# The feed-forward input projections take high and low tokens as one moving operand of 512 columns, and the first hidden piece is split before the last block ends

### What does this kernel compute?

```
...
def swiglu_ffn(x, w1, w3, w2):
    return (jax.nn.silu(x @ w1) * (x @ w3)) @ w2
...
        ff = conv_ffn(x, ffn_in[l], ffn_conv_w[l], ffn_conv_b[l], ffn_out[l])
        x = layer_norm(DEEPNORM_ALPHA * x + ff, ln_ffn_g[l], ln_ffn_b[l])
...
        y = swiglu_ffn(x, w1[l], w3[l], w2[l])
        x = layer_norm_2(DEEPNORM_ALPHA_2 * x + y, ln_g[l, 2], ln_b[l, 2])
...
```

### Which lines change?

The tokens' high and low parts become two halves of one buffer `act_hl`. In the input stages of both networks a new block kind `D` issues two matmuls where there were three: the high weight with 512 columns (high tokens, then low tokens) into a whole PSUM bank, and the low weight with the 256 high columns into the first half of it. A gate or up result so occupies four banks instead of two, in two halves that have to be added: ScalarE copies the second half to SBUF (`save_half`), VectorE adds the first half from PSUM to it (`whole`), and the convolution, the silu and the product read the sum. In the last block the first piece of `hid` is split before VectorE waits for the up half, and TensorE starts the output stage with waits of its own for the PSUM banks that it takes over.

```diff
+D_BLOCK = [("D", s * P, P, 0, s * UNIT) for s in range(CB)]
...
-        act_h = place("act_h", A0, [P, DC, T], F32R)
-        act_l = place("act_l", A0 + 16 * KB, [P, DC, T], F32R)
+        act_hl = place("act_hl", A0, [P, 2, DC, T], F32R)
+        act_h, act_l = act_hl[:, 0, :, :], act_hl[:, 1, :, :]
...
+        f_g = place("f_g", Y1 + 24 * KB, [P, CB, T])
...
+        half_saved = sem("half_saved")
...
-            def ffn(name, conv, ahead, following):
+            def ffn(ahead, following):
 
                 per = {"unit": 8, "silu": 1, **{f"slot{s}": 32 for s in range(4)}}
+
+                def save_half(dst, bank, done):
+
+                    act.wait_ge(unit_done, done)
+                    x = ps[:, bank:bank + 2048].rearrange("p (s two t) -> p s two t", s=CB, two=2)
+                    act.activation(dst[:, :, :], x[:, :, 1, :], ACT.Copy).then_inc(half_saved, 1)
+
                 with act.Fori(0, FB) as i, w.loop(i, 0, FB, per):
-                    hi(6)
+                    begun = w.now("unit") - 4
+                    hi(4)
+                    save_half(f_g, 0, begun + 4)
+                    hi(2)
                     n = w.at("silu")
-                    if conv:
-                        act.wait_ge(conv_done, n + 1)
-                        act.activation(f_a[:, :, :], f_a[:, :, :], ACT.Silu).then_inc(silu_done, 1)
-                    else:
-                        act.wait_ge(unit_done, BASE[name] + 8 * i + 4)
-                        act.wait_ge(silu_used, n + 1)
-                        act.activation(f_a[:, :, :], pair(0).rearrange("p (s t) -> p s t", s=4),
-                                       ACT.Silu).then_inc(silu_done, 1)
+                    act.wait_ge(conv_done, n + 1)
+                    act.activation(f_a[:, :, :], f_a[:, :, :], ACT.Silu).then_inc(silu_done, 1)
                     hi(2)
+                    save_half(f_b, 2048, begun + 8)
...
+                            if kind == "D":
+                                o = ps[:, bank + at:bank + at + 2 * T]
+                                pe.matmul(o, whi[:, slot, k, c:c + P], hi[:, :, kc, :], start=first, stop=False,
+                                          skip_group_check=True)
+                                ins = pe.matmul(o[:, 0:T], wlo[:, slot, k, c:c + P], hi[:, 0, kc, :], start=False, stop=stop,
+                                                skip_group_check=True)
+                                continue
...
-            def ffn(conv, first_of):
+            def ffn(first_of):
                 def gate_up(turning=None):
-                    if conv:
-                        pe.wait_ge(conv_done, w.now("conv") + 1)
-                    else:
-                        pe.wait_ge(silu_done, w.now("silu"))
+                    pe.wait_ge(conv_done, w.now("conv") + 1)
                     w.at("conv")
-                    w.at("silu")
-                    products(F_BLOCK, 4, act_h, act_l, 0, first_of=first_of, turning=turning)
+                    products(D_BLOCK, 4, act_hl, None, 0, first_of=first_of, turning=turning)
                     pe.wait_ge(silu_used, w.at("used"))
-                    products(F_BLOCK, 4, act_h, act_l, 1024)
+                    products(D_BLOCK, 4, act_hl, None, 2048)
 
                 gate_up((first_of, EARLY))
-                per = {"unit": 8, "conv": 1, "silu": 1, "used": 1}
+                per = {"unit": 8, "conv": 1, "used": 1}
                 with pe.Fori(1, FB) as i, w.loop(i, 1, FB - 1, per):
                     gate_up()
-                w.at("used")
 
                 def piece(fresh, last, parity):
                     pe.wait_ge(hidden_ready, w.at("hidden"))
                     for cb in range(NB):
+                        if fresh and cb == 0:
+                            pe.wait_ge(conv_done, w.now("conv") + 1)
+                        elif fresh and cb == 2:
+                            pe.wait_ge(silu_used, w.at("used"))
                         products(T_BLOCK, 1, f_h[parity], f_l[parity], cb * 1024, fresh=fresh, last=last)
...
-                w.at("conv")
                 w.at("used")
-                per = {"unit": 8, "silu": 1, "used": 1, "rounded": 8}
-                if conv:
-                    per |= {"conv": 1, "step": 7}
-                with dve.Fori(0, FB) as i, w.loop(i, 0, FB, per):
+                per = {"unit": 8, "conv": 1, "silu": 1, "used": 1, "rounded": 8, "half": 2, "step": 9 if conv else 1}
+
+                def whole(dst, side, bank):
+
+                    dve.wait_ge(half_saved, w.at("half"))
+                    x = ps[:, bank:bank + 2048].rearrange("p (s two t) -> p s two t", s=CB, two=2)
+                    return tt(dst[:, :, :], x[:, :, 0, :], side[:, :, :], ALU.add)
+
+                def gate_up(i, between=None):
                     w.at("unit", 8)
                     u = w.now("unit")
+                    four_of = (lambda at: slice(4 * i + at, 4 * i + at + 4)) if isinstance(i, int) else (
+                        lambda at: bass.ds(i * 4 + at, 4))
                     lo(3)
+                    dve.wait_ge(unit_done, u - 4)
                     if conv:
-                        dve.wait_ge(unit_done, u - 4)
-                        gate = four(ps[:, 0:1024])
+                        link(whole(f_g, f_g, 0))
 
                         def tap(name):
                             t, r = ROW_AT[name]
-                            return pcol[:, t, bass.ds(i * 4 + r, 4)]
-
-                        link(tt(f_a[:, :, :], gate, wide(tap("cw2"), T), ALU.mult))
+                            return pcol[:, t, four_of(r)]
+
+                        link(tt(f_a[:, :, :], f_g[:, :, :], wide(tap("cw2"), T), ALU.mult))
                         for j, s in ((1, 1), (0, 2)):
-                            link(tt(f_b[:, :, 0:T - s], gate[:, :, 0:T - s], wide(tap(f"cw{j}"), T - s), ALU.mult))
+                            link(tt(f_b[:, :, 0:T - s], f_g[:, :, 0:T - s], wide(tap(f"cw{j}"), T - s), ALU.mult))
                             link(tt(f_a[:, :, s:T], f_a[:, :, s:T], f_b[:, :, 0:T - s], ALU.add))
                             lo(1)
                         link(copy(st[:, 16:17], ident[:, 0:1]))
@@ -1597,18 +1617,22 @@
                         tt(f_a[:, :, :], f_a[:, :, :], wide(tap("cb"), T), ALU.add).then_inc(conv_done, 1)
                         dve.wait_ge(conv_done, w.at("conv"))
                     else:
+                        whole(f_a, f_g, 0).then_inc(conv_done, 1)
+                        dve.wait_ge(conv_done, w.at("conv"))
                         lo(2)
+                    if between:
+                        between()
                     lo(2)
                     dve.wait_ge(unit_done, u)
+                    link(whole(f_b, f_b, 2048))
                     dve.wait_ge(silu_done, w.at("silu"))
-                    dve.tensor_tensor(hid[:, bass.ds(i * 4, 4), :], f_a[:, :, :], four(ps[:, 1024:2048]),
-                                      ALU.mult).then_inc(silu_used, 1)
+                    dve.tensor_tensor(hid[:, four_of(0), :], f_a[:, :, :], f_b[:, :, :], ALU.mult).then_inc(silu_used, 1)
                     lo(1)
                     dve.wait_ge(silu_used, w.at("used"))
 
                 def piece(k, parity, first):
-                    w.at("unit", 4)
                     if not first:
+                        w.at("unit", 4)
                         dve.wait_ge(unit_done, w.now("unit") - 8)
                     src = hid[:, k, :] if isinstance(k, slice) else hid[:, bass.ds(k, 4), :]
                     dve.tensor_copy(f_h[parity][:, :, :], src).then_inc(dve_step, 1)
@@ -1617,8 +1641,11 @@
                                       ).then_inc(hidden_ready, 1)
                     w.at("hidden")
 
-                piece(slice(0, 4), 0, True)
+                with dve.Fori(0, FB - 1) as i, w.loop(i, 0, FB - 1, per):
+                    gate_up(i)
+                gate_up(FB - 1, lambda: piece(slice(0, 4), 0, True))
                 piece(slice(4, 8), 1, True)
+                w.at("unit", 8)
```

### Where does the old version spend its time?

How to read it: one execution, slowest core, us unless ns; L and a number is a source line. 1 busy time by engine, 2 the same in 40 slices (tenths; PEclk the granted TensorE clock), 3 DMA queues, 4 the chain that set the end, 5 groups by cost and what they waited for, 6 DMA issues and landing times.

```text
span 3601.1 us, 53083 instructions
## 1 busy us (share of the span) xinstructions
PE 3408.1 (95%) x23337; PEld 3177.7 (88%) x23337; DVE 1987.3 (55%) x1537; ACT 1307.2 (36%) x831; POOL 0.2 (0%) x4
## 2 busy tenths in 40 slices
PE   7999999989969999999999989899999999999998
PEld 7898899989768999998879878688997899999786
DVE  6446556637657556564564775675445544444455
ACT  3223354433323444433333333233332344344332
POOL 0000000000000000000000000000000000000000
PEclk9999999999989999999989999899999999999999
DMA  8634454648634555555536444365445455555553
GB/s 246 167 117 163 158 184 172 226 169 298 223 105 152 186 177 184 183 179 175 196 131 210 143 147 172 134 216 170 168 169 177 154 185 183 179 186 180 171 197 128
DMA packets 343244, 635.80 MB, mean 177 GB/s; under 512 B 45976, under 2 KB 51780, under 8 KB 341060
## 3 DMA queue, kind: packets, MB, share of 16 engines
q1 hardware_dynamic: 313792, 587.50, 48.8%
q10 hardware_dynamic: 29316, 46.25, 3.8%
HBM read 618.51 MB, written 15.20 MB: 176 GB/s over the span
## 4 chain that ended last, share of the span: by engine, by line
PE 90%; DVE 6%; ACT 1%; DMA 1%; ACTq 1%; issue 1%; DVEq 0%
PE ps L831 53%; PE ps L836 32%; PE ps L867 4%; PE ps L871 2%; DVE wlo L1187 1%; DVE l_a L1230 1%; ACTq L533 1%; DVE tok L1342 1%; DVE tok L1347 0%; DMA wraw<-in_w_in 0%; DVE l_b L1230 0%; ACT whi L530 0%; DMA bias_x<-in_ln_b 0%; ACT n_pt L545 0%; DVE bst L1316 0%
## 5 line engine op out<-in xcount | busy, mean ns | idle before, releaser
L1187 DVE TENSOR_TENSOR wlo<-wraw,whi 128x2048 fp32r<-128x2048 f32 x556 | 1268.0, 2291 | 1038.2 <-ACT whi L530 1028.7
L530 ACT ACTIVATE whi<-wraw 128x2048 fp32r<-128x2048 f32 x556 | 1056.2, 1912 | 1649.9 <-PE ps L831 933.9
L831 PE MATMUL ps<-act_h,whi 128*128 128x256 f32 x4992 | 1427.8, 286 | 16.5 <-DVE wlo L1187 16.5
L831 PE MATMUL ps<-act_l,whi 128*128 128x256 f32 x4992 | 1419.8, 284 | 0.0
L831 PE MATMUL ps<-act_h,wlo 128*128 128x256 f32 x4992 | 1419.4, 284 | 0.0
L831 PEld LDWEIGHTS ps<-act_h,whi 128*128 128x128 f32 x4992 | 965.9, 193 | 20.8 <-issue 10.1
L831 PEld LDWEIGHTS ps<-act_l,whi 128*128 128x128 f32 x4992 | 966.2, 194 | 0.3
L831 PEld LDWEIGHTS ps<-act_h,wlo 128*128 128x128 f32 x4992 | 965.5, 193 | 0.0
L836 PE MATMUL ps<-whi,f_h 128*128 128x512 f32 x704 | 276.1, 392 | 12.4 <-DVE f_l L1616 12.4
L836 PE MATMUL ps<-whi,f_l 128*128 128x512 f32 x704 | 275.8, 392 | 0.0
L836 PE MATMUL ps<-wlo,f_h 128*128 128x512 f32 x704 | 275.5, 391 | 0.0
(11 more groups left out here) (273 smaller groups left out, 2467.5 us busy)
## 6 DMA issues: line engine op xcount, KB each, us to landing
wraw<-in_w_in SPq DMA_DIRECT2D x152, 1024.0 KB, 5.4
wraw<-in_w SPq DMA_DIRECT2D x132, 1024.0 KB, 5.1
wraw<-in_ffn_in SPq DMA_DIRECT2D x88, 1024.0 KB, 5.1
wraw<-in_ffn_out SPq DMA_DIRECT2D x44, 1024.0 KB, 5.1
wraw<-in_w_branch SPq DMA_DIRECT2D x16, 1024.0 KB, 5.1
wraw<-in_w_mix_out SPq DMA_DIRECT2D x16, 1024.0 KB, 5.2
wraw<-in_w_out SPq DMA_DIRECT2D x16, 1024.0 KB, 5.5
wraw<-in_xk SPq DMA_DIRECT2D x16, 1024.0 KB, 5.0
```

What stands on the lines that cost most here:

```text
L530: act.activation(whi[:, slot], wraw[:, slot], ACT.Copy).then_inc(hi_done, 1)
L831: ins = pe.matmul(o, wk, x, start=first and n == 0, stop=stop and n == 2, skip_group_check=True)
L1187: dve.tensor_tensor(wlo[:, slot], wraw[:, slot], whi[:, slot].bitcast(F32), ALU.subtract).then_inc(lo_done, 1)
```

### How long did it take before?

| What | Value |
|---|---|
| time, median of 3 runs | 3605.07 us (3598.89 to 3608.86) |
| the profiled execution's own time | 3602.85 us |
| its span in the trace | 3601.1 us |
| TensorE matmul busy | 3408.1 us, 95% |
| weight loads busy (overlap the matmuls) | 3177.7 us, 88% |
| VectorE busy | 1987.3 us, 55% |
| ScalarE busy | 1307.2 us, 36% |
| mean granted TensorE clock | 0.968 of full speed |
| DMA | 635.80 MB, mean 177 GB/s |
| chain that ended last | PE 90%, DVE 6%, ACT 1%, DMA 1% |

### What did the forecast say?

The prediction took TensorE, never stopping at full clock in the input stages, as the bound, with other engines hidden. 3605 us less 38 for wider matmuls and 16 for the early split gave 3551 us, 8 times in 10 between 3540 and 3572.

### Faster or slower?

The kernel now needs 1.4% less time.

The changed kernel takes 3552.47 us (median of 4 runs, 3552.18 to 3553.78) against 3604.99 us (4 runs, 3598.89 to 3608.86): a ratio of 0.9861, 95% interval 0.9848 to 0.9874, or 52.5 us less. The forecast was 3551 us.

The account below looks back on a forecast made before the run.

Parts of the forecast that it names:

- Three matmuls of 256 columns become one of 512 and one of 256: Both feed-forward input stages: a group goes from 360 to 346.5 ns, 13.5 ns less for each of 2816, 38 us less.
- the case in which they stream as two matmuls: Input stages: the operand of two runs is streamed as two matmuls, only the 16 us remain, 3589 us; no chance of its own.
- The added copies and sums stay off the path: Each half block: ScalarE copy of 1.03 us and VectorE sum of about 1.22 us fit into over 10 us of slack.
- The way to slower: At each of 22 blocks TensorE waits about 3 us and loses 2 us by clock: 110 us, 3661 us; chance of slower 0.03.
- Splitting the first piece ahead: Start of both output stages: removes the 12.4 us wait for f_l and about 2 us of low clock per stage, together 16 us.
- Sum 54 us: Whole kernel: 38 us from the input stages and 16 us from the early split, taken from 3605 us, give 3551 us.

### Why was the prediction right?

The main cause is that two thirds of the input stages' matmul columns now move in matmuls of twice the width. With the new layout, copies, sums and early split all kept and only the 512-column matmul issued as two of 256, the kernel took 3584.62 us against 3552.47, and its pace went back to 120 ns per matmul, as before the change. In the changed kernel a pair takes 346.6 ns where three took 360. Measured between rows of unchanged code on either side of each network, this is worth 37.1 of the 54.9 us that the two networks gained; the other 17.8 us came with the early split of the first hidden piece. The whole kernel went from 3604.99 to 3552.47 us, 52.5 us less.

- *Three matmuls of 256 columns become one of 512 and one of 256, 13.5 ns less for each of 2816 groups, 38 us.* Right, in size too: 13.4 ns by the full windows, 37.1 us between the rows of unchanged code. The paces came from two stages of the kernel before, 120 ns from the input stage and 226.5 ns from the output stage, whose weights were the tokens and whose moving operand was one run of memory. They held for weights and an operand of another kind, and the two runs 16 KB apart cost nothing: the case in which they stream as two matmuls, put at 3589 us, did not occur, and the kernel that issues them as two took 3584.62 us.
- The Trainium skill, page "TensorE: Matmul & The Clock Gate", section "Back-to-back issue gap", gives N / 2.4 + 2.5 ns for N columns as the gap of an isolated matmul at full clock. By it, 109.2 and 215.8 ns, the change would be estimated to gain 2.6 ns a group, 7 us; the traces here show 120 and 226.5 ns, and the measurement decides. The section also says that in a stream of loads and matmuls both set the spacing. The trace agrees that columns alone don't: with the 512 columns issued as four matmuls of 128, matmuls followed each other at 112.7 ns on average.
- *The added copies and sums stay off the path.* Right. In the changed kernel TensorE waits for no other engine within either input stage. The convolution ends about 5 us before the up half does, where 10.5 us were free before. The slack shrank by more than the 3 us that the prediction allowed: the copy also stands behind a weight rounding of 1.9 us on ScalarE, and the up half itself became 0.9 us shorter (64 pairs, 13.4 ns each).
- *The way to slower, 3 us of waiting and a loss of clock at each of 22 blocks.* It did not happen, since of the slack of 10.5 us about 5 were left.
- *Splitting the first piece ahead removes a wait of 6.2 us per network and the low clock behind it, 16 us in all.* Right: with the three narrow matmuls kept and the split ahead in place, the stretches around the networks were 9.6 and 8.2 us shorter than before, 17.8 together; the whole kernel took 3584.62 us beside 3600.32 for the kernel before, 15.7 us less. What the prediction didn't say is that the wide operand alone would have made this wait longer. With the split put back behind the last block, the wait was 9.7 us per network and the kernel took 3578.03 us: the early split is worth 25.6 us beside the wide operand (23.1 us between the rows of unchanged code), since the longer tail of copy, sum and product meets TensorE only there, where no second half block covers it.
- *Sum 54 us.* The stretches around the networks gained 54.9 us in the profiles; the whole kernel gained 52.5 us by medians. The stretches whose code is unchanged differ by more than 4 us from one execution to another, so the difference of 2.4 us can't be assigned to anything.

### What carries over to other kernels?

Where TensorE is never idle and its matmuls are narrower than a PSUM bank allows, take the pace from full windows of two widths, and what joining them gains is the difference times their number; the adding up that it costs goes to engines that have room there. Then look at the end of the stage, where the added tail is covered by nothing: here it would have made the wait 3.5 us longer per network, unless the first piece of the next stage is ready beforehand. Don't carry a price per matmul to widths that no window showed.

### What did the runs show of the hardware that was not expected?

With the 512 columns issued as four matmuls of 128, each with its own load of 128 x 128 weights of four bytes, the matmuls followed each other at 112.7 ns on average (four of 128 and one of 256 in 563 ns), scarcely faster than 256 columns at 120 ns, while 512 columns take 226.5 ns. The time per column falls steeply up to 256 columns (from about 0.87 to 0.47 ns) and little from there to 512 (0.44 ns). The Trainium skill, page "TensorE: Matmul & The Clock Gate", section "LDWEIGHTS (loading the stationary operand)", gives the load as its columns / 1.2 in ns; for 128 columns that is an estimate of 106.7 ns, and the 112.7 ns lie close to it. The records of the loads last 0.19 us and overlap, so it is the distance of their starts that is compared: they start nearly evenly, 107 to 123 ns apart, while matmuls of 128 columns start as little as 0.06 us behind the one before. That speaks for the load as what fills the time; no run had narrow matmuls without a load each, so it isn't proven.
